# Issuing the last weight tiles of a streamed transformer layer against landed or used tiles

## The chip, the cores and the metric

One Trainium2 chip, 8 cores, one launch. Every core runs the same program on its own share of the rows and columns; no core talks to another. The metric is the device time in microseconds of the slowest core. The data type is float32 throughout.

## The reference

One decoder layer on x of 256 tokens x 1024: a sparse attention mixer and a SwiGLU channel mixer, each behind an RMS norm that a modulation by the vector c shifts and scales, and each added back through a gate.

```python
mod = silu(c) @ ada_w[0] + ada_b[0]                      # 6 x 1024
sh_m, sc_m, g_m, sh_f, sc_f, g_f = split(mod, 6)
h = rms_norm(x, norm_mix_w[0]) * (1 + sc_m) + sh_m
x = x + g_m * nsa_mixer(h, ...)                          # compressed, selected and window branches
h = rms_norm(x, norm_ffn_w[0]) * (1 + sc_f) + sh_f
x = x + g_f * ((silu(h @ w_gate) * (h @ w_up)) @ w_down) # hidden width 2816
```

With 256 tokens the 16 chosen blocks hold every key, so the kernel computes the selected branch as plain causal attention.

## The kernel before, in words

The 8 cores are four groups of 64 tokens times two halves of the output columns. A core holds its 64 tokens twice in the 128 partitions, the two copies working on different columns, and reads all its weights once. These weights, 70 MB for each core, are what the program is built around.

**The stream.** `stream_plan` (line 78 on) lists the weights in the order of their use as 74 tiles: 63 of 128 x 2048 numbers (1 MB, 8 KB in each partition), the tile `gates` of 192 KB, and at the end ten `down_end` tiles of 128 x 512 (256 KB). The host lays them out one behind the other in one array, `stream`. In SBUF they go through `ring`, 14 slots of one full tile each; tile n goes to slot n mod 14. The sync engine (SP) walks through the list and issues one DMA for each tile (line 301). From the fifteenth tile on it first waits until the tile that had the slot has been consumed: `mod_used` counts the modulation tiles that VectorE has consumed, `v_used` the two value tiles, `used` all others that TensorE has consumed. Each DMA adds 16 to its slot's semaphore `slot_in[n % 14]`, one for each of the 16 DMA engines that have done their part, and the consumer waits for the full 16.

**The end of the list.** After the attention the channel mixer runs in three rounds r over the hidden columns, `ROUNDS = [512, 512, 384]` for each of the two copies. A round has gate tiles, then up tiles. The tiles this text speaks of, with their places in the list: up1 0 to 3 (51 to 54), down 0 (55), gate2 0 to 2 (56 to 58), up2 0 to 2 (59 to 61), down 1 and down 2 (62, 63), down_end 0 to 9 (64 to 73).

**TensorE in the third round.** `half_round` (line 962) goes over 8 chunks k of the contraction; a chunk is 768 numbers wide in the weights and so may lie across two tiles. It waits for a tile at the first chunk that touches it (`arrived`, line 967 on) and adds 1 to `used` for a tile only behind the last chunk that touches it:

```python
for k in range(KD):
    while there * SLOT < (k + 1) * 2 * n:
        newest = arrived(f"{name}{r}", there)
        there += 1
    ...
    if (k + 1) * 2 * n >= (freed + 1) * SLOT:
        last.then_inc(used, 1)
        freed += 1
```

With n = 384 tile 0 is counted as used behind chunk 2, tile 1 behind chunk 5, tile 2 behind chunk 7. Then the activation is turned by TensorE (`turn_act`, line 998), and `down` (line 987) consumes down 1, down 2 and the ten `down_end` tiles; all its matmuls and those of `half_round` are made by the helper at line 737, once for each copy. VectorE multiplies the sum by the gate and adds x (lines 721 and 722), and SP issues the result (line 303) and waits for it.

Nothing reorders the work: each engine runs its instructions as written, and the DMA queue of SP is filled in the order of the list.

Of the kernel before, what the change touches and what calls it, by code (L numbers as in the profile page):

```python
# [51 lines left out]
NSLOT = 14  # L52
NDOWN = 3
# [17 lines left out]
def stream_plan():  # L71

    plan = []

    for k in range(KD):
        plan += [("mix", k, 2048)]
        plan += [("ck", k // 2, 2048)] if k % 2 == 0 else []
        plan += [("v", k // 4, 2048)] if k % 4 == 0 else []
    plan += [("ffn_mod", n, 2048) for n in range(2)]
    plan += [("q", n, 2048) for n in range(4)]  # L80
    plan += [("cw1", 0, 2048), ("cw1", 1, 2048)]
    plan += [("gates", 0, KD * GATES)]
    plan += [("ffn_mod", n, 2048) for n in range(2, KD - 1)]
    plan += [("gm", n, 2048) for n in range(4)]
    plan += [("w_out", n, 2048) for n in range(4)]
    plan += [("ffn_mod", KD - 1, 2048)]
    for r, n in enumerate(ROUNDS):
        plan += [("down", 0, 2048)] if r == 2 else []
        plan += [(f"gate{r}", j, SLOT) for j in range(16 * n // SLOT)]
        plan += [(f"up{r}", j, SLOT) for j in range(16 * n // SLOT)]  # L90
        plan += [("gf", j, 2048) for j in range(2)] if r == 0 else []
    plan += [("down", n, 2048) for n in range(1, NDOWN)] + [("down_end", n, 512) for n in range(NDOWN_END)]
    return plan


PLAN = stream_plan()
STREAM_AT = [sum(width for _, _, width in PLAN[:n]) for n in range(len(PLAN) + 1)]
PITCH = STREAM_AT[-1] + 64 - STREAM_AT[-1] % 128 + 128
TILE_AT = {(name, n): at for at, (name, n, _) in enumerate(PLAN)}

# [3 lines left out]
USED_AT = {tile: at for at, tile in enumerate(tile for tile in TILE_AT if tile[0] not in MODS + ("v",))}  # L104
# [10 lines left out]
def trunk_kernel(nc, dram):  # L115
    with ExitStack() as ctx:
        def sem(name):
            return ctx.enter_context(nc.semaphore(name))
# [108 lines left out]
        slot_in = [sem(f"slot_in{i}") for i in range(NSLOT)]  # L227
        used, v_used, mod_used, out_ready, out_done = (sem(n) for n in ("used", "v_used", "mod_used", "out_ready", "out_done"))
# [32 lines left out]
        def weights_of(name, n):  # L261

            return ring[:, TILE_AT[name, n] % NSLOT, 0:PLAN[TILE_AT[name, n]][2]]

        def done(name):

            return max(at_n for (n, _), at_n in USED_AT.items() if n == name) + 1
# [19 lines left out]
        @block.sync  # L287
        def _(sp):
            sp.dma_start(x_nat[:, 0, :], dram["x_nat"][0:P, :]).then_inc(x_in[0], 16)
            for n, (name, j, width) in enumerate(PLAN):  # L290
                if n >= NSLOT:

                    before = PLAN[n - NSLOT][0:2]
                    if before[0] == "v":
                        sp.wait_ge(v_used, before[1] + 1)
                    elif before[0] in MODS:
                        sp.wait_ge(mod_used, MOD_AT[before] + 1)
                    else:
                        sp.wait_ge(used, USED_AT[before] + 1)
                at = STREAM_AT[n]  # L300
                sp.dma_start(ring[:, n % NSLOT, 0:width], dram["stream"][:, at:at + width]).then_inc(slot_in[n % NSLOT], 16)
            sp.wait_ge(out_ready, 1)
            sp.dma_start(dram["result"], out_sb[:]).then_inc(out_done, 16)
            sp.wait_ge(out_done, 16)
# [724 lines left out]
def lay_out(inputs):  # L1029
# [29 lines left out]
    for half in range(HALVES):  # L1059
# [27 lines left out]
        stream = np.zeros((P, PITCH), np.float32)  # L1087
        for n, (name, j, width) in enumerate(PLAN):
            stream[:, STREAM_AT[n]:STREAM_AT[n] + width] = m[name][j]
        m = {"stream": stream, **{n: m[n] for n in ("x_nat", "table")}}  # L1090
# [30 lines left out]
```

## Time and profile before

| what | us |
|---|---|
| median of 2 runs | 221.22 (220.81 to 221.63) |
| the profiled execution's own time | 221.15 |
| its span, slowest core (core 1) | 219.3 |
| spans of the 8 cores | 216.6 to 219.3 |
| TensorE busy | 169.8 (77%) |
| VectorE busy | 102.4 (47%) |
| ScalarE busy | 38.4 (18%) |
| GpSimd busy | 28.5 (13%) |
| mean DMA rate over the span | 321 GB/s |

The span runs from a core's first to its last instruction; the execution's own time has the launch around it and is 1.85 us longer. Busy time says how long an engine worked, not whether anything waited for it. The chain that ended last is followed back from the last instruction to whatever released each step.

### The profile page before, as it was taken

To read this page: it belongs to the slowest core of one execution; us is meant where nothing else is said; L and a number is where in the kernel's file an instruction comes from. 1 tells how busy PE (TensorE), PEld (TensorE's weight loads), DVE (VectorE), ACT (ScalarE), POOL (GpSimd) and SP (SyncE) were. 2 spreads that over 40 slices of the span, in tenths; PEclk is the share of its full clock that TensorE was granted. 3 is DMA by queue.
4 is the path that set the end of the run, shared out by engine and by line. 5 is a ranking of instruction groups with operands and counts; after the bars stand their busy time and mean duration, and the time that the engine had idled before them with its cause. 6 is when DMAs were issued, how large, how long until landed. Compare 5 with 4: busy or idle time off the path is not lost.

```text
span 219.3 us, 2064 instructions; the slowest of 8 cores (216.6 to 219.3 us)
## 1 busy us (share of the span) xinstructions
PE 169.8 (77%) x745; PEld 74.9 (34%) x745; DVE 102.4 (47%) x228; ACT 38.4 (18%) x98; POOL 28.5 (13%) x52
## 2 busy tenths in 40 slices
PE   0249999999999985957675696599998565577774
PEld 0103444444443425933333432333422113122431
DVE  0237849084409796937998996304701001010101
ACT  2220100000004200317487601201002000010000
POOL 7038000004960402000000000000000000000000
PEclk9999988898889887888969998579888999999999
DMA  5999999999999999999999999999999999999980
GB/s 140 266 334 327 342 329 333 338 345 330 338 339 342 348 326 351 321 354 335 335 327 330 347 333 341 333 333 360 333 351 338 335 308 345 341 336 341 319 273 30
DMA packets 11243, 70.33 MB, mean 321 GB/s; under 512 B 1248, under 2 KB 1632, under 8 KB 3168
## 3 DMA queue, kind: packets, MB, share of 16 engines
q1 hardware_dynamic: 10944, 69.54, 94.4%
q10 hardware_dynamic: 288, 0.65, 1.1%
q8 instruction: 6, 0.10, 0.2%
q14 instruction: 5, 0.04, 0.1%
HBM read 70.05 MB, written 0.13 MB: 320 GB/s over the span
## 4 chain that ended last, share of the span: by engine, by line
PE 41%; DMA 24%; issue 24%; DVE 5%; POOL 3%; POOLq 0%; ACT 0%; DVEq 0%
DMA ring<-stream 24%; PE bank L761 21%; PE bank L737 12%; DVE blocks L585 4%; PE bank L835 3%; PE bank L772 2%; PE bank L755 1%; PE bank L857 1%; DVE k_nat L591 1%; POOL root L345 1%; PE bank L959 1%; PE bank L845 0%; DVE xn L523 0%; POOL qz L338 0%; PE bank L811 0%
## 5 line engine op out<-in xcount | busy, mean ns | idle before, releaser
L532 DVE CUSTOM_DVE_ANT_0 ring<-ring,c_all,small 128x1024 f32<-128x1024 f32 x44 | 55.1, 1289 | 23.0 <-DMA ring<-stream 22.9
L737 PE MATMUL bank<-ring,h2T 128*64 128x512 f32 (+1 forms) x192 | 45.6, 618 | 12.2 <-DMA ring<-stream 11.6
L761 PE MATMUL bank<-ring,hT 128*128 128x512 f32 x96 | 47.7, 654 | 0.0
L737 PEld LDWEIGHTS bank<-ring,h2T 128*64 128x64 f32 x192 | 14.1, 147 | 40.9 <-DMA ring<-stream 20.4
L761 PEld LDWEIGHTS bank<-ring,hT 128*128 128x128 f32 x96 | 19.4, 208 | 22.6 <-issue 22.6
L345 POOL TENSOR_TENSOR root<-var,minus_half 128x2 f32<-128x2 f32 (+4 forms) x5 | 6.4, 1277 | 77.9 <-DVE var L693 42.1
L737 PE MATMUL bank<-ring,actT 128*64 128x256 f32 x88 | 11.9, 391 | 3.3 <-DMA ring<-stream 1.8
L710 DVE SCALAR_TENSOR_TENSOR sg<-th,bank 128x512 f32<-128x512 f32 (+1 forms) x3 | 1.9, 641 | 22.4 <-ACT th L485 22.4
L365 POOL TENSOR_SCALAR bias<-dist,small 128x256 f32<-128x256 f32 x8 | 8.3, 1037 | 30.8 <-PE bank L755 30.8
L715 DVE SCALAR_TENSOR_TENSOR act_f<-sg,bank 128x512 f32<-128x512 f32 (+1 forms) x3 | 1.9, 644 | 21.3 <-PE bank L737 21.3
L879 PE MATMUL bank<-kT,qz 128*128 128x512 f32 x16 | 10.6, 777 | 0.9 <-DVE negmax L645 0.9
L744 PE MATMUL bank<-c_diag,ones 128*128 128x512 f32 x4 | 3.8, 1094 | 9.4 <-DVE c_diag L513 9.4
L485 ACT ACTIVATE th<-bank 128x512 f32<-128x512 f32 (+1 forms) x3 | 1.7, 563 | 49.8 <-PE bank L737 49.8
L395 ACT ACTIVATE kcv<-bank 128x1024 f32<-128x1024 f32 x2 | 1.9, 1024 | 46.2 <-PE bank L761 46.2
L426 ACT ACTIVATE prob<-prob,negmax 128x256 f32<-128x256 f32 x16 | 8.0, 499 | 9.2 <-DVE negmax L645 9.1
L737 PE MATMUL bank<-ring,hT 128*64 128x512 f32 x32 | 8.9, 695 | 0.0
L737 PEld LDWEIGHTS bank<-ring,actT 128*64 128x64 f32 x88 | 5.5, 136 | 9.8 <-DMA ring<-stream 6.1
L585 DVE TENSOR_TENSOR blocks<-bank,small 64x512 f32<-64x512 f32 (+1 forms) x8 | 7.8, 979 | 1.4 <-PE bank L811 1.3
L890 PE MATMUL bank<-ident,prob 128*128 128x128 f32 x32 | 5.4, 296 | 3.6 <-ACT pt L439 3.5
L835 PE MATMUL bank<-ring,blocks 128*64 128x128 f32 x64 | 5.6, 360 | 3.0 <-DVE blocks L585 3.0
L737 PE MATMUL bank<-ring,oT 128*64 128x512 f32 x32 | 7.6, 616 | 0.0
L645 DVE CUSTOM_DVE_ANT_0 prob<-bank,bias 128x256 f32<-128x256 f32 x16 | 6.2, 422 | 2.2 <-PE bank L879 2.1
(164 smaller groups left out, 149.0 us busy)
## 6 DMA issues: line engine op xcount, KB each, us to landing
ring<-stream SPq DMA_DIRECT2D x63, 1024.0 KB, 26.8
ring<-stream SPq DMA_DIRECT2D x10, 256.0 KB, 21.6
x_nat<-x_nat SPq DMA_DIRECT2D x1, 512.0 KB, 6.3
x_nat<-x_nat ACTq DMA_DIRECT2D x1, 512.0 KB, 11.7
ring<-stream SPq DMA_DIRECT2D x1, 192.0 KB, 22.4
result<-out_sb SPq DMA_DIRECT2D x1, 128.0 KB, 1.7
small<-small ACTq DMA_DIRECT2D x1, 121.0 KB, 6.5
```

The source lines that it names most:

```text
L345: g.tensor_tensor(root[0:parts, w], var[0:parts, w], minus_half[0:parts, 0:w.stop - w.start], ALU.pow).then_inc(root_ready, 1)
L365: g.tensor_scalar(bias[:, m, :], dist[:], slope, None, ALU.mult)
L426: s.activation(prob[:, m % 4, br, :], prob[:, m % 4, br, :], ACT.Exp, bias=negmax[:, m, br:br + 1], scale=-1.0, accum_out=den[:, m, br:br ...
L532: ins = v.tensor_tensor_reduce(part, part, c_all[:], 1.0, small[:, bias_at + a:bias_at + a + 1], ALU.mult, ALU.add, out[:, a:a + 1])
L585: last = v.tensor_tensor(dst, src, spread(spread(pos, 1, count), 1, G), ALU.add)
L645: v.tensor_tensor_reduce(prob[:, m % 4, br, :], bank[S_BANK[m % 2]][:, br * SEQ:(br + 1) * SEQ], bias[:, m, :], 1.0, HUGE, ALU.add, ALU.mi ...
L737: ins = t.matmul(out[TQ * ct:TQ * ct + TQ, 0:n], lhs, rhs[:, ct * n:(ct + 1) * n], start=first, stop=last)
L761: last = t.matmul(bank[banks[tt]][:, :], hT[:, k, tt * P:(tt + 1) * P], w, start=(k == 0), stop=(k == KD - 1))
L772: t.matmul(bank[2][TQ * ct:TQ * ct + TQ, :], select[:, tt, TQ * ct:TQ * ct + TQ], x_nat[:, tt, TILE * ct:TILE * ct + TILE], start=(tt == 0 ...
L835: ins = t.matmul(bank[5][TQ * kv:TQ * kv + TQ, 0:P], blocks[:, kv, l, :], w1[kv][:, l * P:(l + 1) * P], start=(l == 0), stop=(l == STRIDE ...
L879: t.matmul(bank[S_BANK[m % 2]][:, :], qz[:, hp, i, :], kT[:, i // 2].rearrange("p b n -> p (b n)"), start=True, stop=True).then_inc(s_read ...
L890: last = t.transpose(bank[PT_BANK[m % 2]][:, to:to + P], prob[:, m % 4, br, kt * P:(kt + 1) * P], ident[:])
```

## The change

SP gets a second wait ahead of each of the last 18 issues (places 56 to 73). Two new functions say on what. `landed_first(n)` gives a tile that must have landed: three places back for gate2 0 to 2 and up2 0, two places back for down 2; down_end 0 to 3 all wait for down 1 (two to five places back), down_end 4 and 5 for down 2 (five and six back), and down_end 6 to 9 for the tile six places back, down_end 0 to 3. `taken_first(n)` gives a tile that must have been used by TensorE: three places back for up2 1 (gate2 1), up2 2 (gate2 2) and down 1 (up2 0). The old wait for the slot stays.

```diff
@@ -94,6 +94,24 @@
 PLAN = stream_plan()
+
+
+def landed_first(n):
+
+    name, j, _ = PLAN[n]
+    if name == "down_end":
+        return n - (j + 2 if j < 4 else j + 1 if j < 6 else 6)
+    if name == "gate2" or (name, j) == ("up2", 0):
+        return n - 3
+    return n - 2 if (name, j) == ("down", NDOWN - 1) else None
+
+
+def taken_first(n):
+
+    name, j, _ = PLAN[n]
+    return n - 3 if name == "up2" and j or (name, j) == ("down", 1) else None
+
+
@@ -297,6 +315,11 @@
                     else:
                         sp.wait_ge(used, USED_AT[before] + 1)
+                if landed_first(n) is not None:
+                    m = landed_first(n)
+                    sp.wait_ge(slot_in[m % NSLOT], 16 * (m // NSLOT + 1))
+                if taken_first(n) is not None:
+                    sp.wait_ge(used, USED_AT[PLAN[taken_first(n)][0:2]] + 1)
                 at = STREAM_AT[n]
```

On SP, the last issues of the program before, with what each waits for (a row stands for as many issues as its x says; 128x2048 is a full tile, 128x512 a `down_end` tile):

```order
L301 DMA ring<-stream 128x2048 [waits used] x8
L301 DMA ring<-stream 128x2048 [waits mod_used] x2
L301 DMA ring<-stream 128x2048 [waits used] x3
L301 DMA ring<-stream 128x512 [waits used] x10
L303 DMA result<-out_sb 128x256 [waits out_ready]
```

The same place in the changed program (`slot_in11` is the landing of the tile in slot 11, up1 2, and so on):

```order
L324 DMA ring<-stream 128x2048 [waits used] x5
L324 DMA ring<-stream 128x2048 [waits slot_in11,used]
L324 DMA ring<-stream 128x2048 [waits slot_in12,used]
L324 DMA ring<-stream 128x2048 [waits slot_in13,used]
L324 DMA ring<-stream 128x2048 [waits slot_in0,mod_used]
L324 DMA ring<-stream 128x2048 [waits used,mod_used]
L324 DMA ring<-stream 128x2048 [waits used] x2
L324 DMA ring<-stream 128x2048 [waits slot_in5,used]
L324 DMA ring<-stream 128x512 [waits slot_in6,used] x4
L324 DMA ring<-stream 128x512 [waits slot_in7,used] x2
L324 DMA ring<-stream 128x512 [waits slot_in8,used]
```

The issues stand in the same order; only what they wait for has grown (three more `down_end` rows follow, each on the next slot). The other engines' instructions are unchanged.

## Rows read from the trace of the kernel before

**Rows 1.** Spans and granted clock of the cores, the slowest and the quickest.
```profile
core 1: 219.3 us, clock 0.902
core 2: 216.6 us, clock 0.883
```

**Rows 2.** The page: busy tenths of the 16 DMA engines in 40 slices.
```profile
DMA  5999999999999999999999999999999999999980
```

**Rows 3.** The chain that ended last, from 158 us: start, length, what.
```profile
158.45 33.03 DMA ring<-stream
...
191.53 0.76 PE bank L737 x3
```

**Rows 4.** TensorE in order of time, third round: start, length, [idle before].
```profile
191.53 2.16 PE L737 MATMUL bank<-ring,h2T 128*64 128x384 f32 x12 [0.96 <-DMA ring<-stream]
...
194.70 1.51 PE L737 MATMUL bank<-ring,h2T 128*64 128x384 f32 x8 [0.43 <-DMA ring<-stream]
198.00 2.16 PE L737 MATMUL bank<-ring,h2T 128*64 128x384 f32 x12 [1.79 <-DMA ring<-stream]
201.00 2.16 PE L737 MATMUL bank<-ring,h2T 128*64 128x384 f32 x12 [0.84 <-DMA ring<-stream]
...
204.34 1.95 PE L737 MATMUL bank<-ring,actT 128*64 128x256 f32 x16
```

**Rows 5.** The end in order of time, and SP's wait there.
```profile
212.91 3.25 PE L737 MATMUL bank<-ring,actT 128*64 128x256 f32 x20 [0.79 <-DMA ring<-stream]
...
215.51 0.20 PEld L737 LDWEIGHTS bank<-ring,actT 128*64 128x64 f32 x4 [0.43 <-DMA ring<-stream]
...
217.19 0.35 SPq L303 DMA_DIRECT2D result<-out_sb  x1
...
SPq L303 <- DVE out_sb L722: 12.3, 1, 12.3
```

**Rows 6.** SP's issue of down_end 0: start, length; size, us from issue to landing.
```profile
172.35 8.60 SPq L301 DMA_DIRECT2D ring<-stream  x1
...
ring<-stream SPq DMA_DIRECT2D x1, 256.0 KB, 35.7
```

**Rows 7.** An issue, SP's waits, stretches of core 1 (last: DMA share, GB/s).
```profile
70.60 0.33 SPq L301 DMA_DIRECT2D ring<-stream  x1
...
SPq L301 <- PE bank L761: 20.5, 2, 13.7
...
0.00:70.60 70.60, 57.86 (x134) 24.68 (x136) 35.82 (x70) 6.53 (x11) 22.79 (x48) 0.92 0.96 316
0.00:172.35 172.35, 139.38 (x562) 63.09 (x562) 99.75 (x223) 36.85 (x95) 28.46 (x52) 0.88 0.98 329
66.00:71.00 5.00, 5.00 (x15) 1.92 (x15) 4.96 (x12) 2.11 (x3) 0.00 (x0) 1.00 1.02 347
190.00:205.00 15.00, 10.26 (x61) 4.01 (x59) 1.11 (x2) 1.58 (x3) 0.00 (x0) 1.00 1.00 335
```

**Rows 8.** The first issue, and the same stretches of core 1 around it.
```profile
0.80 0.38 SPq L289 DMA_DIRECT2D x_nat<-x_nat  x1
...
0.80:1.90 1.10, 0.00 (x0) 0.00 (x0) 0.00 (x0) 0.19 (x1) 0.86 (x7) 1.00 0.00 0
1.90:2.10 0.20, 0.00 (x0) 0.00 (x0) 0.00 (x0) 0.20 (x1) 0.20 (x1) 1.00 0.34 41
```

**Rows 9.** The same stretches at the end of the stream, core 1.
```profile
211.00:212.00 1.00, 0.98 (x8) 0.20 (x5) 0.00 (x0) 0.00 (x0) 0.00 (x0) 1.00 0.94 299
212.00:213.00 1.00, 0.21 (x4) 0.09 (x4) 0.00 (x0) 0.00 (x0) 0.00 (x0) 1.00 0.64 244
213.00:214.00 1.00, 1.00 (x8) 0.31 (x8) 0.00 (x0) 0.00 (x0) 0.00 (x0) 1.00 0.24 88
214.00:215.00 1.00, 0.98 (x8) 0.31 (x8) 0.00 (x0) 0.00 (x0) 0.00 (x0) 1.00 0.06 25
215.00:216.00 1.00, 1.00 (x8) 0.28 (x8) 0.00 (x0) 0.00 (x0) 0.00 (x0) 1.00 0.01 2
```

## The prediction

> **What bounds the kernel now.** I read the per-core spans first: core 1 is the slowest, 219.3 us, and the quickest core has 216.6 [rows 1]. Then the strips of the page: the 16 DMA engines are 90% busy or more in every slice but the first and the last two [rows 2]. That is a stream at its limit. The chain of waits agrees for the end: from 158.45 us on it is "DMA ring<-stream", 33.03 us in one piece, and behind it a few matmuls [rows 3]. So the whole third round is paced by landings, and the tensor engine only follows: its groups begin right behind a landing (gate2 2 at 191.53, up2 at 194.70, 198.00, 201.00), some 3.2 us apart, after idling 0.4 to 1.8 us for it [rows 4]. Behind the last landing stands a fixed piece: the last tile's matmuls begin at 215.51, then come DVE's two operations, the result's issue at 217.19, its landing, and the end at 219.3 [rows 1, 5]. The end is thus the last tile's landing plus 3.8 us. The change can matter only by what it does to that landing.
>
> How deep is the queue before? The first down_end tile is issued at 172.35 and lands 35.7 us later; SP even stands in that issue for 8.6 us [rows 6]. Count it also in bytes: by 172.35 SP had issued 63 full tiles and the gates tile, 66.3 MB, with 1.2 MB for x and the small table; moved were 329 GB/s x 172.35 us = 56.7 MB [rows 7]. So 10.8 MB, ten tiles, stood issued and unmoved.
>
> **The change, part by part.** No instruction of an engine is added, removed or moved; the last 18 issues of the stream, gate2 0 to down_end 9, get a further wait on SP.
>
> The wait itself costs nothing: SP has nothing else to do, and its next user, the result's issue, waited 12.3 us for DVE [rows 5]. Queued behind a waiting issue are only later weight tiles.
>
> The waits do bite. All up to down_end 0 were issued by 172.35, and now up2 1 must see gate2 2 landed and more, 191.5, and down 1 up2 1, 198.0 [rows 4, 6]. The question is whether any DMA engine that sets a landing runs dry.
>
> Latency first. From the first issue (0.80 us) to the first bytes takes 1.1 to 1.3 us: no traffic in 0.80 to 1.90, a DMA share of 0.34 in 1.90 to 2.10 [rows 8]. I take 1.2 us.
>
> Waits three places back (gate2 0, 1, 2, up2 0): two tiles remain in flight, 6.4 us of work against 1.3. Price nothing; if that cover were gone, 1.3 us for each. The same holds for up2 2, which waits for gate2 2 to be used.
>
> The two tight ones are up2 1 and down 1. A k chunk of the third round is 768 wide and a tile 2048, so "gate2 1 used" is signalled after chunk 5, which needs gate2 2 too. Gate2 2 is there at 191.5, and the first chunk behind it takes 0.76 us (x3 in the chain) [rows 3, 4]. So up2 1 is issued at 192.3 and its bytes flow at 193.5, while the one tile in flight, up2 0, lands at 194.7: a margin of 1.2 us for the slowest DMA engine. Likewise down 1 waits for up2 0 used, which needs up2 1 (198.0): issue 198.8, bytes 200.0, up2 2 lands at 201.0, a margin of 1.0. Down 2 and down_end 0 to 3 wait two places back on a landing: bytes 1.3 us after it, one full tile (3.2) in flight, margin 1.9. The last six hold 1.0 to 1.5 MB in flight, more than 3 us of work. So the slowest engine stays fed at every one of these waits: 0.
>
> The nearest row for such a lean queue is at 70.60, where SP issues a tile after it had waited 13.7 us for a slot. Before that 22 full tiles, the gates tile and x and table were issued, 24.4 MB, and 316 x 70.6 = 22.3 MB moved: 2.1 MB left. Yet in 66 to 71 the share is full and the rate 347 GB/s, above the 335 of 190 to 205, where the queue is deep [rows 7]. Depth as such buys no rate.
>
> Then the gain. A tile has landed when all 16 engines have done their part, and they are not abreast. At the end the share falls from 1.00 to 0.94, 0.64, 0.24, 0.06 and 0.01 in the last five us [rows 7, 9], and the last tile comes at 215.5. So the leaders are over 4 us ahead of the last one, and the mean over the 16, by the idle shares (0.06 + 0.36 + 0.76 + 0.94 + 0.5 x 0.99), is 2.6 us ahead. Bounds: were the engines perfectly abreast, the 299 + 244 + 88 + 25 + 2 = 658 KB of these five us would take 658 / 335 = 2.0 us [rows 7, 9], the last landing would be at 213.0, 2.5 us sooner. The other bound is a loss, in the rivals.
>
> How much of the 2.5 comes? At up2 1's issue an engine more than 1.2 us ahead runs dry and waits, up to some 3 us for the leaders. The rest meanwhile gets what these leave, but each takes only a little more: with all busy an engine moves 335 / 16 = 20.9 GB/s, in 212 to 213, with a third idle, 244 / (0.64 x 16) = 23.8 [rows 7, 9]: 14% more. So the slowest catches up 0.14 x 3 = 0.4 us there, and perhaps 0.1 at each of four later holds, 0.8 in all. Against it: the slowest engine has the same help in the last 4 us today (0.14 x 4 = 0.55), and with the engines abreast that help is gone. Net about -0.25 us. I take -0.25, near zero, and keep -2.5 as the end.
>
> A rule that speaks against the change can be held beside this. Row: the start shows 1.2 us to first bytes on idle memory, and no row shows it alone under load. The Trainium skill, "DMA: Bandwidth & Descriptors", section "Latency and other measured facts", puts a memory access at 0.2 us on average and 2 us at high load, with some 0.6 us to first byte on this path. By an estimate from that page first bytes take up to 2.6 us, the margins of 1.2 and 1.0 turn into -0.2 and -0.4, and the sum would be 0.6 us worse.
>
> Sum: 219.3 - 0.25, plus the 1.85 us around the span (profiled execution 221.15 against its span 219.3), gives 220.9. The profiled execution's 221.15 is as good as the median of the runs, 221.22.
>
> **Rivals.** *The engines come abreast.* If the slow engines take the whole of what the held ones leave, hold after hold, half or all of 2.5 us comes: 218.7 to 219.9, say 219.5. For it: the share's long tail on core 1, and the waits sit where tiles pace the end. Against it: 14% is all that an engine gained when others were idle, and what holds for core 1 need not hold for the others, of which core 2 ends 2.7 us sooner already [rows 1, 9]. Chance 0.22.
>
> *The queue runs dry* (slower). Place: the issues of up2 1, down 1, down 2, down_end 0 and down_end 4. Price: where the data of the new tile come later than the last byte of the one in flight, the stream stops. The most is that nothing at all covers it: 2 x (0.76 + 1.2) + 3 x 1.2 = 7.5 us, 228.5. It decides from first bytes that take over 2.2 us, or when another engine becomes the slowest from tile to tile, since then leaders that were held are late themselves, and each hold costs the mean idle, up to 2.6 - 1.2 = 1.4 us: five of them 7 us. For it: with one tile in flight nine of ten spare tiles are gone. Against it: the landings are evenly spaced and the tail on core 1 lasts over 4 us, so the laggard seems to stay the same; and 2.1 MB left cost nothing at 70.6. Typical price 2 us: 223. Chance 0.2, a third of it over 2%.
>
> *The tensor engine becomes the bound.* Should landings come early, it needs from 201.0 on 3.3 us to down 1 (204.34), 2 x 1.95 and 10 x 0.65 us (3.25 for five tiles): 214.7, against 212.91 + 3.25 = 216.2 today [rows 4, 5]. It caps a gain at 1.5 us, so it bounds the first rival rather than stands alone. Chance 0.03 that it shows.
>
> That the waits do nothing at all is excluded by the issue times (some 20 us ahead of the landings they now wait for); that they do nothing to the last landing is my forecast's neighbour, 221.15.
>
> **How the numbers follow.** Forecast (within 0.7 us of 220.9) 0.55, abreast 0.22, dry 0.2, tensor engine 0.03. Faster by over 2% would be under 216.8, below the 218.7 of perfect balance: 0.03 for what I have not seen. Slower by over 2% is over 225.6: a third of the dry case, 0.07. Within 2%, about what a measurement of this kernel can tell from no change: 0.90. The range: down to 219.2, into the abreast case, and up to 223.2, the dry case's typical price.
>
> **What would show it.** In the changed profile: SP's issues from gate2 0 on each follow a landing, none stands in an issue for microseconds, and issue to landing is 4 to 10 us instead of 31 to 36; tensor groups of the third round still start some 3.2 us apart; the DMA share dips to about 0.9 behind up2 1's issue and stays near 1.0 afterwards; the tail of the share gets steeper, two or three us instead of five. The forecast is wrong if the rate in 190 to 205 falls from 335 to under 320 (dry), or if the last tile's matmuls begin before 214.5 with all earlier landings where they were (abreast).

## The result, and the profile after

| | us |
|---|---|
| before, median of 10 runs | 221.26 |
| changed, median of 11 runs | 226.13 (225.44 to 227.88) |
| ratio | 1.0221, interval 1.0193 to 1.0249 |

The change makes the kernel 2.2% slower, 4.9 us. The forecast was 220.9 us with no measurable difference. Of its rivals the one that came is the queue that runs dry; below, a *hole* is the stretch behind a late issue in which a core's DMA engines have little or nothing to move.

The cores of the changed kernel, where before they were within 2.7 us [rows 1]:

```profile
core 0: 222.9 us, clock 0.878
core 1: 220.4 us, clock 0.880
core 2: 220.3 us, clock 0.910
core 3: 223.2 us, clock 0.887
core 4: 223.6 us, clock 0.898
core 5: 222.4 us, clock 0.877
core 6: 222.8 us, clock 0.900
core 7: 220.6 us, clock 0.907
```

In each pair 0-1, 2-3, 4-5 and 6-7 one core is slower, by 1.2 to 2.9 us. Averaged over all executions the two cores of a pair differ by 0.9 to 1.2 us in the kernel before and in the runs without a hole (e7, e12, e15). They differ by 2.2 to 3.0 us where up2 1, down 1 or gate1 0 is held with one tile in flight or less, and where down 2 alone is. In e1, e4 and e11 it is only 1.2 to 1.4 us.

TensorE of core 4 in the third round, in order of time (start, length, what, idle before), to be held beside [rows 4]:

```profile
192.29 2.16 PE L760 MATMUL bank<-ring,h2T 128*64 128x384 f32 x12 [1.01 <-DMA ring<-stream]
...
194.96 1.51 PE L760 MATMUL bank<-ring,h2T 128*64 128x384 f32 x8
...
200.03 6.76 PE L760 MATMUL bank<-ring,h2T 128*64 128x384 f32 x24 [3.56 <-DMA ring<-stream]
...
207.98 1.95 PE L760 MATMUL bank<-ring,actT 128*64 128x256 f32 x16
```

Up to up2 0 nothing is lost (194.96 against 194.70). Up2 1 comes at 200.03 against 198.00, two us late, down 1 at 207.98 against 204.34, 3.6 us, and the span is 4.3 us longer (223.6 against 219.3). The loss falls at the two places where an issue waits for a used tile, and goes on growing a little behind them.

SP's issue of up2 1 on core 4 (start, length):

```profile
193.24 0.33 SPq L324 DMA_DIRECT2D ring<-stream  x1
```

And the stretches of core 4 behind it (the last three columns are the granted clock, the DMA share and GB/s):

```profile
193.20:193.50 0.30, 0.30 (x4) 0.14 (x2) 0.00 (x0) 0.00 (x0) 0.00 (x0) 1.00 0.13 55
193.50:195.00 1.50, 1.50 (x12) 0.60 (x8) 0.00 (x0) 0.49 (x1) 0.00 (x0) 1.00 0.03 11
195.00:195.50 0.50, 0.50 (x5) 0.30 (x6) 0.48 (x1) 0.43 (x1) 0.00 (x0) 1.00 0.67 98
195.50:196.00 0.50, 0.50 (x7) 0.14 (x2) 0.07 (x1) 0.17 (x1) 0.00 (x0) 1.00 0.71 147
196.00:197.00 1.00, 0.47 (x4) 0.00 (x0) 0.00 (x0) 0.00 (x0) 0.00 (x0) 1.00 0.90 328
```

What moves up to 195 are the last packets of up2 0. New bytes flow from 195.2 to 195.3 on, 2.0 us behind the issue, where the forecast had 1.2 [rows 8]. Up to 196 the engines are busy but move only 98 and 147 GB/s: their first packets are slow. The rate is 328 GB/s from 196 on, 2.8 us behind the issue. Over 190 to 205 core 4 moves 216 GB/s, against 335 on core 1 of the kernel before [rows 7]; the same columns:

```profile
190.00:205.00 15.00, 10.44 (x48) 3.92 (x46) 0.55 (x1) 1.09 (x2) 0.00 (x0) 0.79 0.66 216
```

The tail is as short as was forecast. The share in the last five us of the stream, against 0.94, 0.64, 0.24, 0.06, 0.01 [rows 9]:

```profile
215.00:216.00 1.00, 0.65 (x4) 0.20 (x4) 0.00 (x0) 0.00 (x0) 0.00 (x0) 1.00 1.09 307
216.00:217.00 1.00, 0.67 (x6) 0.22 (x6) 0.00 (x0) 0.00 (x0) 0.00 (x0) 1.00 0.94 301
217.00:218.00 1.00, 0.83 (x6) 0.37 (x8) 0.00 (x0) 0.00 (x0) 0.00 (x0) 1.00 1.01 389
218.00:219.00 1.00, 0.94 (x8) 0.20 (x5) 0.00 (x0) 0.00 (x0) 0.00 (x0) 1.00 0.74 283
219.00:220.00 1.00, 1.00 (x8) 0.40 (x8) 0.00 (x0) 0.00 (x0) 0.00 (x0) 1.00 0.13 41
```

So the engines do come nearly abreast. By the forecast's own measure, the idle shares at the end, the mean of the 16 is 0.9 us ahead of the last one here, against 2.6 before. The last engine was even helped while the leaders stood still: up2 0, the tile in flight at the hold, landed 2.4 to 2.7 us behind gate2 2 on the eight cores (mean 2.6), and 2.9 to 3.7 in the kernel before (mean 3.2). The tile behind it, up2 1, then took 4.7 us on average in place of 3.1. The help is real, and the loss behind it is larger.

### The profile page after: what moved, and what is told of

It is laid out like the page before. It is cut to its first block, busy times and chain, and to the rows that moved or that the text cites. A ratio compares the mean times of both kernels' runs of the same rounds, so it can differ in the third digit from the quotient of the medians.

```text
span 223.6 us, 2082 instructions; the slowest of 8 cores (220.3 to 223.6 us)
## 1 busy us (share of the span) xinstructions
PE 170.6 (76%) x745; PEld 75.1 (34%) x745; DVE 102.7 (46%) x228; ACT 38.6 (17%) x98; POOL 28.5 (13%) x52
## 4 chain that ended last, share of the span: by engine, by line
PE 38%; DMA 28%; issue 24%; DVE 5%; POOL 3%; POOLq 0%; ACT 0%; DVEq 0%; SPq 0%
DMA ring<-stream 28%; PE bank L784 20%; PE bank L760 9%; DVE blocks L608 3%; PE bank L858 2%; PE bank L795 2%; PE bank L778 1%; PE bank L880 1%; DVE k_nat L614 1%; POOL root L368 1%; PE bank L982 1%; PE bank L868 0%; DVE xn L546 0%; POOL qz L361 0%; PE bank L834 0%
## 5 line engine op out<-in xcount | busy, mean ns | idle before, releaser
L760 PE MATMUL bank<-ring,h2T 128*64 128x512 f32 (+1 forms) x192 | 46.6, 630 | 15.4 <-DMA ring<-stream 14.8
L784 PE MATMUL bank<-ring,hT 128*128 128x512 f32 x96 | 46.3, 638 | 0.0
L760 PEld LDWEIGHTS bank<-ring,h2T 128*64 128x64 f32 x192 | 14.7, 153 | 44.5 <-DMA ring<-stream 23.2
L784 PEld LDWEIGHTS bank<-ring,hT 128*128 128x128 f32 x96 | 18.9, 203 | 21.7 <-issue 21.5
L902 PE MATMUL bank<-kT,qz 128*128 128x512 f32 x16 | 12.5, 905 | 0.9 <-DVE negmax L668 0.9
L760 PE MATMUL bank<-ring,hT 128*64 128x512 f32 x32 | 8.2, 644 | 0.0
```

Of the source, the lines that this page charges most:

```text
L760: ins = t.matmul(out[TQ * ct:TQ * ct + TQ, 0:n], lhs, rhs[:, ct * n:(ct + 1) * n], start=first, stop=last)
L784: last = t.matmul(bank[banks[tt]][:, :], hT[:, k, tt * P:(tt + 1) * P], w, start=(k == 0), stop=(k == KD - 1))
L902: t.matmul(bank[S_BANK[m % 2]][:, :], qz[:, hp, i, :], kT[:, i // 2].rearrange("p b n -> p (b n)"), start=True, stop=True).then_inc(s_read ...
```

## The experiments

All ratios are to the kernel before on the same chip. In the diffs a line is one of `landed_first` or `taken_first`.

| kernel | what waits | ratio | interval |
|---|---|---|---|
| changed | all 18 | 1.0221 | 1.0193 to 1.0249 |
| e1 | landed only, up2 and down 1 three back | 1.0083 | 1.0055 to 1.0111 |
| e2 | the three for use only | 1.0221 | 1.0172 to 1.0270 |
| e3 | the three for use: two back landed | 1.0168 | 1.0126 to 1.0210 |
| e4 | down 2 and down_end only | 1.0101 | 1.0059 to 1.0144 |
| e5 | up2 1 for use only | 1.0151 | 1.0087 to 1.0216 |
| e6 | down 1 for use only | 1.0166 | 1.0095 to 1.0238 |
| e7 | all, 2 MB in flight at each issue | 0.9999 | 0.9978 to 1.0021 |
| e8 | changed, TensorE kept busy | 1.0221 | 1.0175 to 1.0266 |
| e9 | up2 1, two back landed, only | 1.0079 | 1.0053 to 1.0106 |
| e10 | down 2, two back landed, only | 1.0099 | 1.0064 to 1.0133 |
| e11 | down_end only | 1.0077 | 1.0049 to 1.0104 |
| e12 | as e7, from gate0 0 on | 1.0002 | 0.9984 to 1.0021 |
| e13 | e5 and 0.26 MB on 8 engines | 1.0190 | 1.0150 to 1.0229 |
| e14 | e5, rows 16 KB further apart | 1.0143 | 1.0103 to 1.0183 |
| e15 | before, rows 16 KB further apart | 1.0001 | 0.9983 to 1.0020 |
| e16 | gate1 0, two back landed, only | 1.0064 | 1.0040 to 1.0087 |
| e17 | up2 1, one back landed, only | 1.0206 | 1.0191 to 1.0221 |
| e18 | e7 with up2 1 two back | 1.0074 | 1.0058 to 1.0091 |

### Which waits cost: e1 to e4

e1, the waits for use become waits for a landing three places back:

```diff
-    if name == "gate2" or (name, j) == ("up2", 0):
+    if name in ("gate2", "up2") or (name, j) == ("down", 1):
         return n - 3
-    return n - 3 if name == "up2" and j or (name, j) == ("down", 1) else None
+    return None
```

> The three waits for a used tile (up2 1, up2 2, down 1) become waits for a tile landed three places back; all else as in the changed kernel. Theory A (the stream runs dry at up2 1 and at down 1, because 'used' comes with one tile in flight and that tile nearly done): ratio to before 0.998 to 1.005, the PE gap ahead of up2 1 back to under 2 us, DMA share 0.98 or more from 190 to 210. Theory B (any queue as short as two or three tiles loses rate all through the third round): 1.012 or more, with the loss spread over all tiles. Theory C (engines abreast, masked until now by A): 0.990 to 0.996.

e2, `landed_first` returns None for all:

> Only the three waits for a used tile stay (up2 1, up2 2, down 1); no wait for a landed tile. Theory A: 1.018 to 1.024, as the changed kernel, with two holes of 2 to 3 us in the DMA share, behind gate2 2's landing and behind up2 1's. Theory B: about half the loss, 1.005 to 1.012.

e3, up2 1, up2 2 and down 1 wait for the landing two places back, and nothing waits for use:

> up2 1, up2 2 and down 1 wait for the landing two places back in place of the three waits for use: the same one full tile in flight at the issue, but without TensorE's 0.8 us (or 1.6 at the lower clock) behind the landing. Theory A with the delay as the main part: 1.004 to 1.010, holes of about 1 us. If the lower TensorE clock is what makes the second hole, the clock stays at full speed and down 1 costs no more than up2 1. Theory B or a start-up of 2 us and more by itself: 1.012 to 1.018.

e4, the waits of gate2, up2 and down 1 are gone, those of down 2 and down_end stay:

> Only down 2 (two back) and the ten down_end tiles keep their waits for a landed tile; gate2, up2 and down 1 are issued as before. Theory A: 0.998 to 1.006; down 2 has one tile in flight and may show one short dip. Theory B: 1.006 or more, as the last third of the round is short of tiles.

The three waits for use alone give the whole loss, 1.0221. Without them 0.8% is left, more than theory A allowed, and e4 has it too: it sits in down 2 or down_end. Holding for a landing in place of a use (e3) saves a part only; 1.0168 is what a start-up of 2 us and more was expected to give. Theory B, a loss spread over all tiles, is out for the three-back waits: e4 has none of them and loses no less than e1.

### One hole at a time, and no hole: e5 to e8

e5 and e6 keep one wait for use each, e7 keeps all waits but places them so that 2 MB is in flight at every issue:

```diff
     if name == "down_end":
-        return n - (j + 2 if j < 4 else j + 1 if j < 6 else 6)
-    if name == "gate2" or (name, j) == ("up2", 0):
-        return n - 3
-    return n - 2 if (name, j) == ("down", NDOWN - 1) else None
+        return n - (j + 3 if j < 4 else j + 2 if j < 8 else j + 1)
+    return n - 3 if name in ("gate2", "up2") or name == "down" and j else None
```

> Of all new waits only the one of up2 1 (for gate2 1 used). Theory A (each hole costs its own restart, some 2 us): 1.008 to 1.012; the DMA share has one hole, about 192 to 196, and the TensorE clock may fall behind it. Theory D (the two holes belong together: the second is deep only because TensorE's clock has fallen in the first): 1.005 or less.

> Of all new waits only the one of down 1 (for up2 0 used). At its issue the one tile in flight is up2 2. Theory A: 1.008 to 1.012, one hole about 199 to 203. Theory D: the clock is at full speed when up2 0 is used, so down 1 is issued 0.8 us behind up2 1's landing and not 1.7, and the cost is 1.004 or less.

> All 18 waits stay, all for a landed tile, placed so that at each issue two full tiles' worth (2 MB) is still in flight: gate2, up2, down 1 and down 2 three places back; down_end 0 to 3 wait for up2 2, 4 to 7 for down 1, 8 and 9 for down 2. Theory A (only holes cost, and two tiles are enough): 0.998 to 1.003. Theory E (a bounded queue costs in the tail even so): 1.005 or more. If engines kept abreast are worth anything: below 0.998.

e8 is the changed kernel with work that nobody reads, ahead of TensorE's wait for up2 1:

```diff
                     while there * SLOT < (k + 1) * 2 * n:
+                        if (name, r, there) == ("up", 2, 1):
+                            pe.wait_ge(gf_ready, 1)
+                            for _ in range(20):
+                                t.transpose(bank[4][:, 0:P], ident[:], ident[:])
                         newest = arrived(f"{name}{r}", there)
```

> The changed kernel, and TensorE makes 20 transposes of the identity into bank 4 (nobody reads them) while it waits for up2 1. Theory D: the clock stays at 1.00 from 196 to 206, up2 0 is counted as used 0.8 us sooner, down 1 goes out sooner, and the ratio falls from 1.022 to 1.016 to 1.019. Theory A without the clock: 1.020 to 1.024, since the hole is there before the clock falls.

One hole costs 1.5 or 1.7%, more than the 0.8 to 1.2% that was expected, and two together only 2.2%. Core 0 of e5 issues up2 1:

```profile
194.25 0.33 SPq L320 DMA_DIRECT2D ring<-stream  x1
```

The stretches of core 0 behind it:

```profile
194.20:196.50 2.30, 2.30 (x14) 0.97 (x12) 0.11 (x1) 0.55 (x2) 0.00 (x0) 0.87 0.00 0
196.50:197.00 0.50, 0.50 (x4) 0.17 (x4) 0.44 (x1) 0.50 (x1) 0.00 (x0) 1.00 0.86 246
200.00:210.00 10.00, 8.16 (x43) 3.25 (x43) 0.56 (x1) 0.49 (x1) 0.00 (x0) 0.83 0.99 290
```

And core 1, its neighbour, in the same run:

```profile
195.00:200.00 5.00, 2.85 (x17) 1.11 (x19) 0.00 (x0) 0.00 (x0) 0.00 (x0) 1.00 1.01 421
200.00:210.00 10.00, 7.76 (x61) 3.82 (x57) 0.56 (x1) 0.49 (x1) 0.00 (x0) 1.00 0.98 290
```

Core 0 has nothing for over 2.2 us behind its issue. Core 1 has had its own hole and streams at 421 GB/s in 195 to 200, above the 335 of before [rows 7]. Core 0 ends at 223.2 us, core 1 at 218.6. In this stretch one's hole is the other's gain, as if the two shared a supply; the metric takes the slower. (Each core's times count from its own first instruction, so setting two cores side by side takes it that they start together.) That the two cores of a pair share one memory's bandwidth is what the Trainium skill says in "HBM Reference", section "Specifications (TRN2)"; the 421 beside the 0 agree with it. The sharing doesn't explain, though, why two holes don't add. Averaged over all eight cores and all executions the spans grow by 2.6 us in e5, 2.7 in e6 and only 3.4 in e2, which has both. One candidate is the slow stretch that is told below, which the two holes would share; it was not tried.

e7 holds every tile and costs nothing: it is the depth at the issue that decides, not the waits, and two full tiles are enough. It does not try the gain from engines abreast, because two tiles in flight hardly hold the leaders. On its slowest core, core 2, the end of the stream is:

```profile
211.00:212.00 1.00, 0.80 (x8) 0.24 (x6) 0.00 (x0) 0.00 (x0) 0.00 (x0) 0.81 0.99 369
212.00:213.00 1.00, 1.00 (x8) 0.22 (x4) 0.00 (x0) 0.00 (x0) 0.00 (x0) 0.81 0.74 268
213.00:214.00 1.00, 1.00 (x8) 0.43 (x8) 0.00 (x0) 0.00 (x0) 0.00 (x0) 0.81 0.13 49
214.00:215.00 1.00, 1.00 (x10) 0.25 (x6) 0.00 (x0) 0.00 (x0) 0.00 (x0) 0.81 0.04 14
```

By the same measure the mean engine is some 2.0 us ahead of the last there, against 2.6 on core 1 before and 0.9 in the changed kernel.

e8 asks about the clock. In the changed kernel core 4's TensorE ran at a granted clock of 0.50 of full, the lower level of 1.2 GHz, from 199 to 205, behind the 3.56 us in which it had idled for up2 1. There up2 0 was counted as used 1.7 us behind up2 1's landing. At full clock gate2 1 had been counted 1.0 us behind gate2 2's landing. The slowest core of e8, core 6, with the transposes:

```profile
196.56 2.85 PE L995 MATMUL bank<-ident 128*128 128x128 f32 x20
199.34 2.59 PE L760 MATMUL bank<-ring,h2T 128*64 128x384 f32 x12
...
196.00:200.00 4.00, 4.00 (x28) 2.95 (x26) 0.00 (x0) 0.00 (x0) 0.00 (x0) 0.81 0.99 309
200.00:206.00 6.00, 4.93 (x25) 1.71 (x21) 0.55 (x1) 0.00 (x0) 0.00 (x0) 0.81 0.78 280
```

The clock no longer falls to 0.50 on any core, and the ratio is 1.0221 as before. But e8 is no clean trial: on six of the eight cores the transposes ran on past up2 1's landing and held TensorE themselves, so that down 1 was issued 1.3 to 3.0 us behind that landing. Its interval, from 1.0175, also reaches into what theory D expected (1.016 to 1.019). The changed kernel's own trace says more. Its core 0 has a clock of 1.00 from 199 to 205, issues down 1 only 1.0 us behind up2 1's landing, and ends at 222.9, 0.7 us before core 4. So most of the loss is there without the low clock. What a low clock can cost shows on e5's core 0, which waited for gate2 2 in this stretch:

```profile
188.75 7.06 PE L756 MATMUL bank<-ring,h2T 128*64 128x384 f32 x24 [2.65 <-DMA ring<-stream]
190.00:194.00 4.00, 4.00 (x16) 1.49 (x14) 0.00 (x0) 0.00 (x0) 0.00 (x0) 0.50 0.46 180
```

At 0.50 the used signal came 3.2 us behind gate2 2's landing in place of 1.0 to 1.2 on the other seven cores, up2 1 was issued 0.7 us after up2 0 had landed, and this core ended at 223.2, where the other late cores of the run had 220.9 to 221.4.

### What is left, and how much delay matters: e9 to e12

e9, e10 and e11 each keep a single piece; e12 holds from place 37 on, three places back. The last line of `landed_first` in e9 and in e10:

```diff
+    return n - 2 if (name, j) == ("up2", 1) else None
```

```diff
+    return n - 2 if (name, j) == ("down", NDOWN - 1) else None
```

e11 has the two lines of the change on `down_end` alone, and e12, behind e7's line on `down_end`:

```diff
+    return n - 3 if n >= 37 else None
```

> Of all new waits only one: up2 1 waits for gate2 2 landed (two places back). Against up2 1's wait for use alone (1.015) it is issued some 0.8 us or more sooner. Theory A with a start-up of 2.1 to 2.3 us from issue to first bytes: bytes come 2.2 us behind the landing, the slowest DMA engine needs 3.1 us, so the slowest loses nothing and only the leaders stand still: 1.002 to 1.006. If any hold that leaves one tile in flight costs the same whatever its delay: 1.012 to 1.016.

> Only down 2's wait (up2 2 landed, two places back). It is one of two candidates for the 0.8% that were left without the waits for use. If it is the place: 1.005 to 1.010, with the dip at 200 to 203. If the down_end waits are: 0.998 to 1.003.

> Only the ten down_end waits, as in the changed kernel: the other candidate. At down_end 0 one full tile is in flight, from down_end 4 on 1 to 1.25 MB. If the tail is the place: 1.004 to 1.010, with under 300 GB/s from 205 to 212. If down 2 is: 0.998 to 1.003.

> As the kernel with 2 MB in flight at each issue, but the three-places-back waits begin at gate0 0 (place 37) and hold through all three rounds. If holding the leading DMA engines is worth anything, it shows here over three rounds: below 0.997. If only holes matter: 0.998 to 1.003. If the bound sometimes lets the queue run dry where TensorE is the later one: above 1.004.

Each of the three pieces costs 0.8 to 1.0%, though the forecast gave the last two 1.9 us of margin and more. The expectations missed this: e9 was to cost 0.2 to 0.6% or 1.2 to 1.6%, and of e10 and e11 one was to cost nothing. e9 against e5 prices the delay: issued at the landing instead of behind the use, up2 1 costs 1.7 us in place of 3.3. e9's core 0 issues up2 1:

```profile
192.11 0.34 SPq L320 DMA_DIRECT2D ring<-stream  x1
```

Its stretches from there on:

```profile
192.10:193.50 1.40, 1.40 (x8) 0.69 (x10) 0.00 (x0) 0.00 (x0) 0.00 (x0) 0.81 0.21 88
193.50:194.00 0.50, 0.50 (x4) 0.16 (x2) 0.00 (x0) 0.00 (x0) 0.00 (x0) 0.81 0.38 66
194.00:194.50 0.50, 0.50 (x4) 0.00 (x0) 0.00 (x0) 0.00 (x0) 0.00 (x0) 0.81 1.53 229
```

The engines are not all dry here, yet most of them stand still. New bytes flow from about 194.0 on, and up2 0's last byte lands at 194.5, so even the last engine is hardly without work. The tiles behind are late all the same: up2 1, up2 2 and down 1 land 3.8 us apart on this core, and 3.5 on the mean of the eight, where the kernel before has 3.1. So this loss is not a dry last engine. It is a stream that stays slow, as core 0's rate shows:

```profile
200.00:210.00 10.00, 7.04 (x43) 3.00 (x41) 0.55 (x1) 0.49 (x1) 0.00 (x0) 0.81 0.97 295
```

e12 shows again that two tiles in flight cost nothing, from gate0 0 on.

### The start-up and the slow stretch: e13 to e18

e5's holes left a second thing: from 200 to 210 both cores move 290 GB/s at a share of 0.98 to 0.99, where the kernel before moved 326 and 322 on cores 1 and 0. Over all eight cores it is 290 to 301 against 315 to 327. The engines are busy and slower, for ten us in which no issue is late. e13 adds behind up2 1's issue:

```diff
+                if (name, j) == ("up2", 1):
+                    for i in range(4):
+                        rows = slice(8 * i, 8 * i + 8)
+                        sp.dma_start(xn[rows].rearrange("p t n -> p (t n)"), dram["stream"][rows, 0:2048]).then_inc(skewed, 16)
```

> up2 1's wait for use alone (1.015 before), and right behind up2 1's issue four extra loads of 8 rows x 8 KB, which only 8 of the 16 DMA engines carry (0.26 MB that nobody uses): these 8 fall 1.5 us behind the others. Theory F (engines abreast get in each other's way): the rate in 200 to 210 returns from about 290 to about 320 GB/s, and the ratio stays at 1.015 or falls although more is loaded. If the step between engines doesn't matter: the rate stays at about 290 and the ratio rises by some 0.3% to 1.018.

e14 and e15 add 4096 numbers to `PITCH`, with e5's wait and without it:

> up2 1's wait for use alone, and the rows of the stream lie 16 KB further apart in memory. If engines abreast collide by their addresses, another pitch changes the slow stretch: the ratio leaves 1.015 by 0.004 or more either way. If it isn't the addresses: 1.012 to 1.018 and the same 280 to 308 GB/s.

> The kernel before with the rows of the stream 16 KB further apart: what the pitch does by itself. 0.998 to 1.002 if the pitch is no matter.

e16 has e9's hold at gate1 0, e17 holds up2 1 until up2 0 has landed, e18 is e7 with up2 1 two places back:

> One hold like that of e9 (two places back landed, one tile in flight), but at gate1 0, 27 tiles ahead of the end where e9's had 14. If only the hold itself costs: 1.004 to 1.008, as e9. If the slow stretch behind it lasts to the end: 1.012 or more. If it lasts some ten us: as e9.

> up2 1 alone is held, until up2 0 (one place back) has landed: nothing is in flight at its issue. If load on the memory makes the start-up long, first bytes come 1.2 to 1.6 us behind the issue where both cores of a pair are dry; if it is fixed behind this queue, 2.1 to 2.3 us again. The ratio: the slowest engine loses the start-up and the slow first packets, some 3 us, and the slow stretch: 1.018 to 1.026.

> As the kernel with 2 MB in flight (1.000), but up2 1 waits for the landing two places back (e9's hold, 1.008), and no burst of issues follows it. If the burst makes the slow stretch: 310 GB/s and more from 200 to 210 and a ratio of 1.002 to 1.005. If the hole itself does: 285 to 305 GB/s and 1.006 to 1.010.

e16's core 1 shows how long the slow stretch lasts:

```profile
150.00:155.00 5.00, 5.00 (x22) 1.68 (x20) 3.34 (x5) 0.00 (x0) 0.00 (x0) 0.81 0.46 139
155.00:160.00 5.00, 3.99 (x22) 1.33 (x20) 3.24 (x7) 0.00 (x0) 0.00 (x0) 0.81 1.00 336
160.00:165.00 5.00, 3.12 (x12) 0.55 (x8) 0.00 (x0) 0.00 (x0) 0.00 (x0) 0.81 0.99 293
165.00:170.00 5.00, 3.35 (x12) 0.92 (x14) 0.00 (x0) 0.00 (x0) 0.00 (x0) 0.81 0.98 324
170.00:180.00 10.00, 8.45 (x34) 2.26 (x30) 0.69 (x1) 1.47 (x3) 0.00 (x0) 0.81 1.01 347
```

In 160 to 165 all eight cores move 293 to 308 GB/s, against 329 to 357 in the kernel before. The stretch ends by itself some 15 us behind the hole; the price, 1.0064, is about e9's 1.0079, and the 50 us of full stream behind it win nothing back. Its cause stays open. The burst of issues is out: e18 has none and still shows 293 and 299 GB/s in 200 to 205 and 205 to 210 on its slowest core, at the same price. The row pitch, at least against one other pitch, is out (e14 against e5, e15 at 1.0001). Engines out of step (e13) gave 324 GB/s in 200 to 205 on the slowest core, but 304 in 205 to 210 and 300 in 195 to 200, and a ratio no better. Over 200 to 210 its eight cores move 304 to 322 GB/s, which is part of the way back only, so theory F is neither shown nor excluded.

e17 shows the start-up most plainly. Core 7 issues up2 1 at 192.43, and its neighbour, core 6, at 194.28:

```profile
192.43 0.34 SPq L320 DMA_DIRECT2D ring<-stream  x1
...
194.28 0.33 SPq L320 DMA_DIRECT2D ring<-stream  x1
```

The stretches of core 7 (the first three) and of core 6 behind these issues:

```profile
192.40:193.30 0.90, 0.90 (x8) 0.69 (x8) 0.25 (x1) 0.59 (x2) 0.00 (x0) 0.81 0.00 0
193.30:193.80 0.50, 0.50 (x4) 0.17 (x4) 0.31 (x1) 0.49 (x1) 0.00 (x0) 0.81 1.19 246
195.00:200.00 5.00, 2.92 (x12) 1.19 (x14) 0.00 (x0) 0.00 (x0) 0.00 (x0) 0.67 1.02 418
...
192.00:194.20 2.20, 2.20 (x12) 0.66 (x8) 0.00 (x0) 0.00 (x0) 0.00 (x0) 0.81 0.25 104
194.30:196.50 2.20, 2.20 (x14) 0.98 (x12) 0.55 (x1) 1.09 (x2) 0.00 (x0) 0.81 0.00 0
196.50:197.00 0.50, 0.24 (x2) 0.00 (x0) 0.00 (x0) 0.00 (x0) 0.00 (x0) 0.81 0.65 180
195.00:200.00 5.00, 1.74 (x9) 0.48 (x8) 0.45 (x1) 0.60 (x1) 0.00 (x0) 0.73 0.64 218
```

Same program, same place: core 7's bytes come 0.9 us behind the issue, core 6's over 2.2 us. That is neither of the two expected cases, which had both cores alike. All four pairs are so: 0.9 to 1.0 us on the core that ends at 219.5 to 220.5 us, and 2.1 to 2.5 us on the one that ends at 222.4 to 223.3. The quick core starts while its neighbour's queue runs out (104 GB/s) and moves 418 GB/s in 195 to 200, in the first part of which its neighbour still waits for first bytes. So the start-up is about 1 us where it comes first in the pair, as at the kernel's begin, and over 2 where the neighbour streams at its full rate. That the neighbour's load makes the difference is the likely reading, but not the only one: the core that starts late is also the slower of its pair each time, and no run parts the two.

## Why the prediction failed

- *What bounds the kernel, and that the waits bite*: right. Issue to landing fell from 31 to 36 us to 4 to 7 at up2 1, down 1 and down_end 0.
- *Waits three places back cost nothing*: right, in e7 and e12 to within some 0.2%. The row at 70.60, 2.1 MB in flight at full rate, carried exactly this case and no leaner one.
- *The latency of 1.2 us*: the first step that failed. It was read from a memory without load [rows 8] and used where the other core of the pair streams. In its place stand 2.0 us in the changed kernel, 2.1 to 2.5 where the queue of a late core ran dry in e5, e6 and e17, and up to another us of slow first packets: some 3 us to full rate. The cover was shorter too. Up2 1 was issued 1.0 us behind gate2 2's landing, not 0.8, and up2 0 landed 2.5 us behind it, not 3.2, so 1.5 us of work were left in place of 2.4, and the last engine did run dry.
- *"The slowest engine stays fed: 0"*: the second step that failed. The sum took a hold that only the leaders feel as free. In e9 the last engine had work nearly all the time, and e10 and e11 had a full tile in flight. Even so each of the three costs 1.7 to 2.2 us, and in e9 the three tiles behind up2 0 land 3.5 us apart (mean of the eight cores) in place of 3.1. (The last six issues hold 1.0 to 1.25 MB in flight, not up to 1.5.)
- *The rule held beside it*, from "DMA: Bandwidth & Descriptors", section "Latency and other measured facts", of the Trainium skill, had 2 us at high load, and e17's 0.9 against 2.2 agrees with its sense. The 0.6 us that the prediction made of it was an eighth of what came, since it counted late first bytes at two holds alone.
- *The price of a hole*: missed in the sum. It is start-up, then slow packets, then a stream at 278 to 313 GB/s for about ten us. No row of before showed the last, and how the 4.9 us divide among the three was not measured.
- *The gain of 0.25 us, and the rival of 2.5*: no net gain came. The help for the last engine did, about 0.5 us at the first hold where the forecast had 0.4, and the tail did get short. Both were outweighed by the slower tiles behind. Whether engines abreast without a hole would gain anything stays open: e7 and e12, at 1.000, held the leaders too little to tell.
- *The rival "the queue runs dry"* had the mechanism, the places and the point of decision (2.2 us to first bytes), with a typical price of 2 us for a true one of 4.9. It was held at a chance of 0.2, with the latency taken as known. Whether its other condition came true, that another engine becomes the slowest, stays open. The range ended at 223.2 although its upper bound was 228.5.

## What to carry to other kernels

Before holding a stream back, count what is in flight at the issue on the slowest tile, and hold it against the start-up under load: here two 1 MB tiles (6 us) were safe and one (3 us) was not, whatever it waited for. That the last engine still had work didn't make a hold free either. The latency read at the idle start was a lower end, not a value. And while one core of a pair stood still, the other ran faster, so the slower of the two, which sets the time, lost more than the mean.

## What the runs showed of the hardware

- A DMA behind a dry queue: first bytes 0.9 to 1.0 us behind the issue on one core of a pair, 2.1 to 2.5 on the other (e17). In the changed kernel the first packets then moved at 98 and 147 GB/s, under half of the rate, for some 0.7 us.
- While its neighbour's queue is dry a core moves 418 to 421 GB/s, against 335 [rows 7] with both.
- Behind a hole cores stream at 278 to 313 GB/s in 200 to 210 (e5, e9, e14, e17, e18), against 315 to 327 before, at nearly a full share, also at another row pitch and without a burst of issues; the cause is open.
- At the end of the kernel before, the 16 engines are some 4 us apart on core 1 [rows 9]. While the leaders are held, the tile in flight lands some 0.5 us sooner.
